# The second mixer's units in another order, with two products of its scanned state on GpSimd

## What was changed

The gelu input moves from units 4 to 7 to the last four (18 to 21), v and the g input come ahead of r, and the work on the units is spread over the rounds anew on TensorE, ScalarE and VectorE. The four products of VectorE with the gate (`gelu_outer`) and with the scanned state (`lru_out`) are replaced by eight products on GpSimd, first state times input, then times gate, with two semaphores of their own. Buffers move with this: the decays of the lru branch go into the gate buffer, the key gain into the state buffer, the cumulated sums into four buffers instead of two. The bonus products go into the projection, after units 19 and 20. Of the rounds' loops only the lines that are kept or new are shown; the old ones stand above.

```diff
-LX0, LY0, R0, RK0, RV0, WA0, GL0, N_ODD = 0, 4, 0, 4, 8, 12, 13, 22
-U_LX, U_LY, U_WA, U_K, U_R, U_V, U_GL = 0, 4, 8, 9, 13, 17, 21
+LX0, R0, RK0, RV0, WA0, GL0, N_ODD = 0, 0, 4, 8, 12, 13, 22
+U_WA, U_K, U_V, U_GL, U_R, U_LY = 4, 5, 9, 13, 14, 18
...
+            def lru_hidden(j):
+
+                pool.wait_ge(tile_copied, COPIED["mix1"] + U_LY + j + 1)
+                pool.wait_ge(*pe_done("bonus", j))
+                nc.gpsimd.tensor_tensor(GATE[:, j, :], tile(14 + j), raw(U_LY + j), ALU.mult).then_inc(lru_hidden_done, 1)
+
+            def lru_out(j):
+
+                pool.wait_ge(*act_done("gelu", j))
+                pool.wait_ge(lru_hidden_done, j + 1)
+                nc.gpsimd.tensor_tensor(GATE[:, j, :], GATE[:, j, :], raw(U_LY + j), ALU.mult).then_inc(lru_out_done, 1)
+
+            for j in range(4):
+                lru_hidden(j)
+                lru_out(j)
...
+                def bonus(j):
+                    pe.wait_ge(*dve_done("bonus0", j))
+                    step(mm(PS[4 + j][:], cst("blk1"), GATE[:, j, :]), "bonus", j)
+
                 leading_units(u0, [dense_bank(name, j)[:] for j in range(LEAD)], name)
                 for j in range(LEAD, N_ODD):
                     part(j, 0, 4)
                     if j == LEAD + 1:
                         spread(("pre", name))
+                    if 5 <= j <= 8:
+                        lru_gates(j - 5)
+                    if j == 7:
+                        low_rank(0)
                     part(j, 4, KT)
                     if j == LEAD:
                         rms_of(("pre", name), (tile(0), dve_done("sum", name)))
+                    elif j == 8:
+                        low_rank(1)
+                    elif j == 9:
+                        low_rank(2)
+                        low_rank(3)
+                    elif j == 10:
                         key_squares()
+                    elif j in (12, 13):
+                        key_roots(2 * j - 24)
+                        key_roots(2 * j - 23)
+                    elif j in (19, 20):
+                        bonus(2 * j - 38)
+                        bonus(2 * j - 37)
+                pe.wait_ge(tile_copied, c0 + N_ODD)
...
-                            pe.wait_ge(*dve_done("bonus", q))
+                            pe.wait_ge(*dve_done("bonus", 3))
...
                         for j in range(4):
                             ins = pe.transpose(PS[4 + q][:, col(j)], tile(base + j)[:, col(tt)], cst("ident"))
                         step(ins, "rtok", tt, q)
...
+                def lru_decay_square(i):
+                    act.wait_ge(*act_done("la", i))
+                    if i >= 2:
+                        act.wait_ge(*dve_done("lmult0", i - 2))
+                    else:
+                        act.wait_ge(*pe_done("kk2"))
+                    a(lru_square(i), GATE[:, i, :], ACT.Square, "lsq", i, chain=False)
+
+                def gelu_gate(i):
+                    act.wait_ge(*dve_done("gelu0", i))
+                    a(raw(U_LY + i), raw(U_LY + i), ACT.Sigmoid, "gelu", i, scale=float(np.sqrt(8 / np.pi)), chain=False)
...
+                    elif j >= U_LY:
+                        i = j - U_LY
+                        act.wait_ge(*(dve_done("gelu0", i - 1) if i else dve_done("kgated", 3)))
+                        a(STATE[:], raw(j), ACT.Square, "gelu0", i, scale=float(np.sqrt(0.044715)), chain=False)
+                        if i:
+                            gelu_gate(i - 1)
+                        else:
+                            act.wait_ge(*dve_done("shift", U_GL))
+                            a(tile(GL0), tile(GL0), ACT.Sigmoid, "gsig", chain=False)
                     else:
-                        if U_K <= j < U_R:
-                            act.wait_ge(*dve_done("gelu", j - U_K))
-                        elif j == U_R:
-                            act.wait_ge(*dve_done("lmult0", 3))
-                        elif j == U_V:
-                            act.wait_ge(*dve_done("lscan", 3))
+                        if U_V <= j < U_GL:
+                            act.wait_ge(*dve_done("lgated", j - U_V))
+                        elif j >= U_R:
+                            act.wait_ge(*dve_done("lscan", j - U_R))
...
+                    if j == 6:
                         act.wait_ge(*dve_done("shift", U_WA))
                         a(tile(WA0)[0:64], tile(WA0)[0:64], ACT.Tanh, "wtanh", chain=False)
+                    if 5 <= j <= 8:
+                        i = j - 5
+                        act.wait_ge(*pe_done("lgate", i))
+                        a(tile(i), PS[6][:], ACT.Sigmoid, "lr", i, bias=v("lba", i), chain=False)
+                        a(tile(14 + i), PS[7][:], ACT.Sigmoid, "lgate", i, bias=v("lbx", i), chain=False)
+                    if 7 <= j <= 9:
+                        key_square(j - 7)
+                        low_rank_gates(j - 7)
+                    if j == 9:
+                        low_rank_gates(3)
+                        key_square(3)
+                    elif j == 10:
+                        act.wait_ge(*pe_done("kk2"))
+                        a(tile(22), PS[6][:], ACT.Sqrt, "kksd", bias=v("eps6"), chain=False)
+                    elif j == 11:
                         act.wait_ge(*dve_done("lam"))
                         for i in range(4):
+                            act.wait_ge(*act_done("lr", i))
+                            a(GATE[:, i, :], tile(i), ACT.Exp, "la", i, scale=LRUV[:, 8 + i:9 + i], chain=False)
                         for i in range(4):
                             act.wait_ge(*act_done("la", i))
                             a(tile(i), tile(i), ACT.Tanh, "ltanh", i, scale=LRUV[:, 12 + i:13 + i], chain=False)
+                        key_decays(0)
+                    elif j == 12:
+                        lru_decay_square(0)
+                        lru_decay_square(1)
+                        key_decays(1)
+                        lru_decay_square(2)
+                        lru_decay_square(3)
+                        key_gain(0)
+                    elif j == 13:
                         for i in range(4):
                             act.wait_ge(*dve_done("lmult0", i))
+                            a(tile(i), tile(i), ACT.Relu, "lrelu", i, chain=False)
                         for i in range(4):
                             act.wait_ge(*act_done("lrelu", i))
+                            a(tile(i), tile(i), ACT.Sqrt, "lmult", i, chain=False)
+                        key_gain(1)
+                    elif j == 15:
+                        key_decays(2)
+                        key_decays(3)
+                        key_gain(2)
+                    elif j == 16:
+                        key_gain(3)
+                gelu_gate(3)
                 act.wait_ge(unit_used, u0 + N_ODD)
                 for i in range(4):
+                    act.wait_ge(lru_out_done, i + 1)
                     a(tile(Y_MIX[1][i]), GATE[:, i, :], ACT.Copy, "ylru", i, chain=False)
...
                 def gelu_inner(j):
+                    x = raw(U_LY + j)
                     dve.wait_ge(*act_done("gelu0", j))
-                    g = GATE[:, j, :]
-                    d(stt(g, g, 1.0, tile(LY0 + j), ALU.add, ALU.mult), "gelu0", j, chain=False)
-
-                def gelu_outer(j):
-                    dve.wait_ge(*act_done("gelu", j))
-                    g = GATE[:, j, :]
-                    d(ve.tensor_tensor(g, g, tile(LY0 + j), ALU.mult), "gelu", j, chain=False)
+                    dve.wait_ge(lru_hidden_done, j + 1)
+                    d(stt(x, STATE[:], 1.0, x, ALU.add, ALU.mult), "gelu0", j, chain=False)
+
+                def lru_gated(j):
+                    dve.wait_ge(*act_done("lgate", j))
+                    d(ve.tensor_tensor(tile(14 + j), tile(14 + j), tile(8 + j), ALU.mult), "lgated", j, chain=False)
...
+                def queries_decayed(j):
+
+                    k, r = tile(RK0 + j), tile(R0 + j)
+                    dve.wait_ge(*dve_done("shift", U_R + j))
+                    dve.wait_ge(*dve_done("lscan", j))
+                    d(stt(GATE[:, j, :], r, v("rk", j), k, ALU.mult, ALU.mult), "bonus0", j)
+                    d(ve.tensor_tensor(r, r, cumulated(j), ALU.mult), chain=False)
+                    d(ve.tensor_tensor(k, k, tile(18 + j), ALU.mult), "rkb", j, chain=False)
+
+                def bonus(j):
+                    dve.wait_ge(lru_hidden_done, j + 1)
+                    d(ve.tensor_tensor(tile(14 + j), PS[4 + j][:], tile(RV0 + j), ALU.mult), "bonus", j, chain=False)
 
                 for j in range(N_ODD):
                     dve.wait_ge(unit_used, u0 + j + 1)
+                    o = tile(j) if j < U_WA else raw(j)
+                    if j >= U_LY + 2:
+                        dve.wait_ge(lru_out_done, j - 1 - U_LY)
+                    elif j >= U_WA + 2:
+                        dve.wait_ge(*dve_done("shift", j - 2))
```

(166 more changed lines are left out.)

48 lines of the change are left out of this document (removed).

## The program it belongs to

```python
def _odd_mixer(h, w_in, w_out, ...):
    p = h @ w_in                                  # 1024 -> 2816, 22 units of 128 columns
    ps, lx, ly = _split(p, (RWKV_SHIFT, LRU_WIDTH, LRU_WIDTH))
    ps = ps + (_token_shift(ps) - ps) * rwkv_mu
    r, k, v, wl, al, gl = _split(ps, RWKV_SPLITS)
    w = -jax.nn.softplus(-(rwkv_w0 + jnp.tanh(wl) @ rwkv_w2).astype(f32)) - 0.5
    decay = jnp.exp(-jnp.exp(w))
    a = jax.nn.sigmoid(rwkv_a0 + al @ rwkv_a2)
    g = jax.nn.sigmoid(gl) @ rwkv_g2
    kk = _l2norm(_heads(k * rwkv_k_k, RWKV_HEADS))
    k = k * (1.0 + (a - 1.0) * rwkv_k_a)
    ...
    y = _rwkv7_scan(...)
    ...
    bonus = (jnp.sum(rh * kh * rwkv_r_k, -1, keepdims=True) * vh).reshape(B, T, RWKV_W)
    y_rwkv = ((y.astype(h.dtype) + bonus) * g)
    xb = _causal_dwconv(lx, lru_conv_w) + lru_conv_b
    xblk = _heads(xb, LRU_BLOCKS)
    gate_r = jax.nn.sigmoid(jnp.einsum('btki,kij->btkj', xblk, lru_wa).reshape(B, T, LRU_WIDTH) + lru_ba).astype(f32)
    gate_i = jax.nn.sigmoid(jnp.einsum('btki,kij->btkj', xblk, lru_wx).reshape(B, T, LRU_WIDTH) + lru_bx).astype(f32)
    log_a = -LRU_C * gate_r * jax.nn.softplus(-lru_lambda.astype(f32))
    mult = jnp.sqrt(jnp.maximum(-jnp.expm1(2.0 * log_a), 0.0))
    hl = _linear_scan(jnp.exp(log_a), mult * gate_i * xb.astype(f32))
    y_lru = hl.astype(h.dtype) * jax.nn.gelu(ly)
    return jnp.concatenate([y_rwkv, y_lru], -1) @ w_out
```

## Where the time went without the edit

| | us |
|---|---|
| median of three runs | 2840.76 |
| the profiled execution | 2842.56 |
| its span | 2840.8 |
| TensorE busy | 2681.2 (94%) |
| VectorE busy | 1560.1 (55%) |
| ScalarE busy | 1033.4 (36%) |
| GpSimd busy | 18.8 (1%) |
| window 2180 to 2200: TensorE busy, of 20.00 | 10.15 |
| window 2250 to 2260: TensorE busy, of 10.00 | 1.71 |

### Profiler output for the unedited kernel

The page is one execution under the profiler, slowest core; times in us unless marked ns, Lnnn a source line. Parts: engine busy times, 40 slices in busy tenths (PEclk is TensorE's granted clock), DMA queues, the critical chain, the costliest instruction groups (busy, mean ns, idle before and its releaser), DMA issues.

```text
span 2840.8 us, 37601 instructions
## 1 busy us (share of the span) xinstructions
PE 2681.2 (94%) x15612; PEld 2132.8 (75%) x15612; DVE 1560.1 (55%) x2235; ACT 1033.4 (36%) x1536; POOL 18.8 (1%) x39
## 2 busy tenths in 40 slices
PE   7999799989999999999999999999997788999997
PEld 4766575668888788777888877888875587788886
DVE  6975877575244663645533447424465765553344
ACT  3354536443223354224322234223345422432222
POOL 0100000000000000000000000000000000000000
PEclk9999999999999998999999999999999899999998
DMA  8611222122322221011323232232321100232322
GB/s 318 226 60 60 99 102 67 45 82 85 108 97 82 89 75 38 31 36 62 104 83 110 83 110 82 82 111 91 95 82 60 53 4 3 74 104 84 109 77 72
DMA packets 71448, 243.90 MB, mean 86 GB/s; under 512 B 7920, under 2 KB 8176, under 8 KB 70256
## 3 DMA queue, kind: packets, MB, share of 16 engines
q1 hardware_dynamic: 66240, 222.11, 24.0%
q0 software_dynamic: 5040, 19.40, 1.9%
HBM read 239.38 MB, written 2.10 MB: 85 GB/s over the span
## 4 chain that ended last, share of the span: by engine, by line
PE 87%; DVE 6%; ACT 3%; issue 2%; DMA 1%; SPq 0%; DVEq 0%; ACTq 0%
PE bank L413 86%; ACT work L1462 1%; DVE work L2088 1%; DMA work<-w_ada 1%; ACT weights_high L1528 1%; PE bank L619 1%; DVE weights_low L2105 1%; DVE residual L2088 1%; DVE work L2282 1%; DVE rstd L2095 0%; DVE work L2305 0%; ACT normed L1462 0%; DMA residual<-x_in 0%; ACT L1462 0%; ACT silu_gate L1462 0%
## 5 line engine op out<-in xcount | busy, mean ns | idle before, releaser
L413 PE MATMUL bank<-normed,weights_high 128*128 128x512 f32 x4848 | 1543.5, 400 | 36.8 <-ACT normed L1462 36.8
L413 PEld LDWEIGHTS bank<-normed,weights_high 128*128 128x128 f32 x4848 | 914.7, 191 | 266.9 <-issue 81.1
L413 PE MATMUL bank<-normed,weights_low 128*128 128x512 f32 x2424 | 955.6, 394 | 0.0
L1528 ACT ACTIVATE weights_high<-ring 128x1024 fp32r<-128x1024 f32 (+2 forms) x431 | 420.8, 979 | 902.3 <-PE bank L413 902.2
L2105 DVE TENSOR_TENSOR weights_low<-ring,weights_high 128x1024 fp32r<-128x1024 f32 (+2 forms) x431 | 484.0, 1126 | 445.4 <-ACT weights_high L1528 441.8
L413 PEld LDWEIGHTS bank<-normed,weights_low 128*128 128x128 f32 x2424 | 462.1, 191 | 97.7
L413 PE MATMUL bank<-hidden,weights_high 128*128 128x512 f32 x1408 | 433.6, 389 | 0.0
L413 PEld LDWEIGHTS bank<-hidden,weights_high 128*128 128x128 f32 x1408 | 264.3, 188 | 54.8
L2478 DVE TENSOR_TENSOR silu_gate<-bank,rstd 128x512 f32<-128x512 f32 x176 | 120.9, 690 | 325.0 <-PE bank L413 325.0
L413 PE MATMUL bank<-hidden,weights_low 128*128 128x512 f32 x704 | 273.9, 389 | 0.0
L413 PE MATMUL bank<-work 64*64 64x64 f32 (+6 forms) x1600 | 145.9, 315 | 7.3 <-ACT work L1462 3.5
(11 more groups left out here) (254 smaller groups left out, 1914.6 us busy)
## 6 DMA issues: line engine op xcount, KB each, us to landing
ring<-w_k SPq DMA_DIRECT2D x303, 512.0 KB, 3.4
ring<-w_d SPq DMA_DIRECT2D x64, 384.0 KB, 3.0
ring<-w_d SPq DMA_DIRECT2D x64, 320.0 KB, 2.9
work<-w_ada POOLq DMA_DIRECT2D x32, 512.0 KB, 6.2
work<-w_shift SPq DMA_DIRECT2D x4, 1024.0 KB, 13.8
work<-w_ada SPq DMA_DIRECT2D x7, 512.0 KB, 19.4
constants<-cst_in SPq DMA_DIRECT2D x1, 2176.0 KB, 19.8
residual<-x_in SPq DMA_DIRECT2D x4, 512.0 KB, 6.2
```

What stands on the lines that cost most here:

```text
L413: return pe.matmul(o, lhsT, rhs, start=start, stop=stop, skip_group_check=True)
L1528: nc.scalar.activation(WH[:, u % SPLIT, 0:w], RING[:, u % SLOTS, 0:w], ACT.Copy).then_inc(unit_high, 1)
```

## Forecast, written ahead of the run

TensorE was taken to set the projection's pace, below full speed because of waits and low clock. 15 to 22 us there plus 6 to 10 in the tail were summed as 21 to 32, likeliest 24: 2817 us, range 2803 to 2834.

## Measured

The kernel needs nearly the same time, 0.39% less.

The changed kernel takes 2831.62 us (2827.01 to 2836.64, seven runs); the kernel before, measured beside it, 2842.65 us (2838.84 to 2847.65, seven runs). The ratio is 0.9961 (0.9948 to 0.9974): 11 us faster, with 7 to 15 us in the interval. The forecast was 2817 us, 24 us faster, with 2834 us as the upper end of the range. The profiled execution of the changed kernel took 2828.75 us, with a span of 2826.7 us against 2840.8.

What follows compares the result with a forecast made beforehand.

Steps and rivals of the forecast that it cites:

- TensorE's own need: Projection: units cost some 98 us, plus 24 small products of about 0.5 us and four bonus products, about 112 us.
- The tail: Last product to first mask: decays leave it, the chain through GpSimd takes 9 to 13 us, giving back 6 to 10.
- The projection: TensorE takes 144 us but needs about 112; 15 to 22 us of the difference come back.
- the other 32: Projection: us of TensorE waiting for ScalarE and VectorE and of low clock; 10 to 17 expected to remain.
- the forecast's lower end: Whole kernel: the smallest summed gain, 21 us, of 21 to 32, likeliest 24.
- VectorE's 100 us: Projection: VectorE has about 100 us of work against TensorE's 112.
- its risk: Crowded rounds 11 to 14 starve TensorE and drop its clock; with a slow GpSimd chain about 2850 us; slower 0.05.

## Review

### Why the gain was there, and half of what was forecast

**The main cause of the gain is the order of units and rounds, and not the use of GpSimd.** The stage is counted here from the eight 128x1 products of the norm, just ahead of unit 4, to the first product of the solve. With the new order (and the buffers and waits that go with it) and all products on VectorE it is 15.7 us shorter than before (187.9 to 172.2), and the kernel 18 us faster. With the old order and the products on GpSimd it is 3.4 us shorter. With both, as changed, 12.7 us shorter and the kernel 11 us faster. The order works in two places, both read from the traces: TensorE's waits inside the projection fell from 19.5 to 11.2 us, above all because the squares of the keys no longer wait for ScalarE (10.0 us before, nothing after), and two heads' decays no longer lie behind the last unit. Which of the many moves inside the order brings how much wasn't isolated. What is lacking of the forecast lies mostly in the projection, where 15 to 22 us were forecast and 9.0 came: the forecast put TensorE's own need there 5 us too low.

**The tail: right, at its edge.** The forecast was that a chain through gelu, its gate and GpSimd takes 9 to 13 us in place of VectorE's 19.3, and gives 6 to 10 back. It took 13.1 and gave 6.2, both at the dear end. A GpSimd product of 128x512 took 1.26 to 1.30 us (the first, beside a VectorE product, 1.56) where VectorE takes 0.69, and VectorE itself was slowed beside it. The Trainium skill's page "GPSIMD Engine Reference", section "3.1 Elementwise — side-by-side cycle accounting", has an f32 `tensor_tensor` add of 2048 elements at 1.96 times VectorE's time; here, for a product of 512 elements, it is 1.8 to 1.9 times, near that. With the products on VectorE the tail was 10.4 us.

**The projection: the failed step.** The forecast said that TensorE needs about 112 of 144 us, that 10 to 17 of the other 32 remain, and that 15 to 22 come back. 9.0 came back. The term that was mis-sized is TensorE's own need. It took a small product as about 0.5 us, which is one of the two records that each full product (128x128 by 128x512) has; with every one of them made twice in the changed kernel, one showed 0.86 us. With that the need is 98 us for the units (the 18 from 4 to 21; the half of unit 3 that the forecast named with them lies ahead of its 144 us) plus 19: eight gate products 6.9, four low-rank pairs 3.4, the squares 1.1, four roots 3.4, four bonus 3.4, the norm's eight products of 128x128 1.0. That is 117 after, and as much before, where the bonus was outside but the squares came in four pieces of about 1.05. What could be recovered was 27 us, not 32, and 18 of the 135 us remained, just above the 17 that were the upper end of what was forecast. So some 5 of the 6 us by which the gain fell short of the forecast's lower end are the need, and 1 is what remained. Of the 18 us 11.2 are waits, and 3.4 are lost in two groups that ran slowly behind a wait: two gate products took 3.47 us instead of 1.96, two bonus products 3.82 instead of 1.88. The last 3 to 4 us weren't traced.

**Why so much remained.** The forecast compared sums, VectorE's 100 us (98 were measured) with TensorE's 112, and concluded that TensorE would set the pace. The sum hides that the work is crowded. From 2170 to 2190 ScalarE is busy 18.9 of 20 us, and VectorE waits 2.12 us for ScalarE's part of a unit's split; from 2180 to 2220 VectorE is busy 38.3 of 40 us.

```profile
2177.66 1.23 DVE L2155 TENSOR_TENSOR weights_low<-ring,weights_high 128x1024 fp32r<-128x1024 f32 x1 [2.12 <-ACT weights_high L1555]
```

VectorE's copies of units 12, 15 and 18 begin at 2174.88, 2202.29 and 2218.46: 9.1 us for a unit up to 15, where a unit costs TensorE 5.4, and 5.4 us from there to 18. So the crowding lay about where the forecast had named it as its risk, in rounds 11 to 14; what the forecast missed is that VectorE doesn't catch up behind it, so that the input of the bonus products comes late and TensorE waits 4.03 us for it. Taking 5.3 us of work from VectorE in rounds 13 to 17 brought the masks nearly 4 us forward; adding 3.4 us of root products to TensorE moved VectorE's copies by 0.1.

The other long wait lies outside the rounds that the forecast named: 3.13 us before the second pair of gate products (2123.05). It ends when ScalarE has emptied the banks of the first pair, and ScalarE comes to that late, behind VectorE's copy of unit 5 and a table load:

```profile
2119.61 0.72 ACT L1489 ACTIVATE work<-constants,modulation 128x512 f32<-128x512 f32 x1 [1.25 <-DVE constants L2935]
2120.35 1.28 ACT L1489 ACT_TABLE_LOAD   x1
2121.64 1.27 ACT L1489 ACTIVATE work<-bank,vectors 128x512 f32<-128x512 f32 x2
```

VectorE is busy 9.7 of 10 us from 2110 to 2120, mostly with the convolutions. No run took this wait away, so what it costs isn't shown.

**Not forecast: 2.4 us given back after the first mask.** In the 8 us behind the first mask the granted clock is 0.50 of full, or 1.2 GHz, after the change, and 1.00, or 2.4 GHz, before it. The second matrices, first before, then after the change:

```profile
2269.78 1.98 PE L413 MATMUL bank<-work 64*64 64x128 f32 x64 [1.07 <-DVE work L2941]
...
2254.05 3.69 PE L436 MATMUL bank<-work 64*64 64x128 f32 x64 [2.44 <-DVE work L2991]
```

After the change TensorE had been idle 3.13 us before its first matrices, 3.73 before the turns to token order and 2.44 before the second matrices; before the change the 9 us ahead of the second matrices had waits of 0.61 and 1.07 alone. So the distance from the first mask to the solve grew from 23.5 to 26.0 us. It is 25.6 us with all products on VectorE, so it goes with the order and not with GpSimd.

The sum as measured is 9.0 + 6.2 - 2.4, or 12.7 us unrounded, for the stage, as against 21 to 32 forecast. The kernel's 11 us agrees with it within its interval of 7 to 15.

### What to carry to other kernels

Compare two engines round by round and not by their sums: an engine with less work over a stage still sets the pace where its work is crowded, and doubling the other engine's work there shows it at once. Count a product by all its records before a floor is built on it. An idle engine is a good place for work beside a chain, and a bad one for work in it: eight products on GpSimd shortened the old order by 3.4 us, where nothing waited for them soon, and lengthened the new one by 3.0, where the last copy, the bonus and the masks did.

### What the runs showed of the hardware

A VectorE product beside a GpSimd product is stretched. The changed kernel's VectorE and GpSimd at the first of these products:

```profile
2223.62 0.69 DVE L2921 TENSOR_TENSOR work<-work 128x512 f32<-128x512 f32 x1
2224.23 1.75 DVE L2922 TENSOR_TENSOR work<-work 128x512 f32<-128x512 f32 x1
2225.91 0.68 DVE L2935 TENSOR_TENSOR constants<-bank,rstd 128x512 f32<-128x512 f32 x1
```

```profile
2223.88 1.56 POOL L420 TENSOR_TENSOR silu_gate<-work,constants 128x512 f32<-128x512 f32 x1 [1734.28 <-PE bank L436]
```

The product that begins under GpSimd's takes 1.75 us, not 0.69, and ends 0.5 us after it, as if it had waited for it; likewise the split of 128x1024 takes 1.59 to 1.62 us beside GpSimd, and 1.22 without it. The product from a bank and one SBUF tensor (2240.55, 0.69 us) that starts 0.15 us behind the start of a GpSimd product isn't stretched. This fits the Trainium skill's page "SBUF — State Buffer", section "Who interferes with whom", by which a VectorE instruction with two SBUF inputs contends with a GpSimd instruction that reads SBUF, since its second input comes through the shared interface.

VectorE's reciprocal of 128x512 took 3.35 us (2170.54), five times a product of the same size; it stands in round 11, just ahead of the three rounds of VectorE that took 9.1 us each in the mean.
